# Expert loops of a two-layer DiT: row gathers six experts ahead, gate and up weights on their own semaphores

## The diff under test

GpSimd issues the gathers of experts 0 to 5 first and then alternates scatter n, gather n+6. The gate and up loads of an expert signal `gu_in`, the down load `d_in`. SyncE issues gate and up after `gu_done` of the expert four before, and down after its `y_done`. TensorE waits for `gu_in` before the gate and up products and for `d_in` before the down product. The four slots of `W` and of `xg` stay.

```diff
--- before.py
+++ after.py
@@ -1059,7 +1059,8 @@
 
         r.y_out = m.sem(f"{L}_y_out")
         r.h_turned, r.h_out = m.sem(f"{L}_h_turned"), m.sem(f"{L}_h_out")
-        r.w_in = [m.sem(f"{L}_w_in{s}") for s in range(UNROLL)]
+        r.gu_in = [m.sem(f"{L}_gu_in{s}") for s in range(UNROLL)]
+        r.d_in = [m.sem(f"{L}_d_in{s}") for s in range(UNROLL)]
         r.pass_done = m.sem(f"{L}_pass_done")
         route(nc, m, io, r)
         experts(nc, m, io, r)
@@ -1076,9 +1077,9 @@
     for part in parts:
         if part < 2:
             name, w = (("gate", wg(m, s)), ("up", wu(m, s)))[part]
-            sp.dma_start(w, io[f"moe_w_{name}"][r.layer, e].rearrange("(p k) n -> p k n", p=P)).then_inc(r.w_in[s], 16)
+            sp.dma_start(w, io[f"moe_w_{name}"][r.layer, e].rearrange("(p k) n -> p k n", p=P)).then_inc(r.gu_in[s], 16)
         else:
-            sp.dma_start(wd(m, s), io["moe_w_down"][r.layer, e].rearrange("(k p) n -> p k n", p=P)).then_inc(r.w_in[s], 16)
+            sp.dma_start(wd(m, s), io["moe_w_down"][r.layer, e].rearrange("(k p) n -> p k n", p=P)).then_inc(r.d_in[s], 16)
 
 
 def route(nc, m, io, r):
@@ -1339,7 +1340,6 @@
         y = sb("y", [P, 2, D])
 
         q = m.sem
-        w_in = r.w_in
         hf_done, y_done, gu_done, x_turned, y_out, pass_done = r.hf_done, r.y_done, r.gu_done, r.x_turned, r.y_out, r.pass_done
         h_turned, h_out = r.h_turned, r.h_out
         scattered = [q(f"{L}e_scattered{i}") for i in range(2)]
@@ -1378,8 +1378,11 @@
                 with sp.Fori(1, npass * GI) as g:
                     for s in range(UNROLL):
 
+
+                        sp.wait_ge(gu_done, g * UNROLL + s - 1)
+                        expert_load(sp, m, io, r, (g % GI) * UNROLL + s, s, (0, 1))
                         sp.wait_ge(y_done, g * UNROLL + s - 1)
-                        expert_load(sp, m, io, r, (g % GI) * UNROLL + s, s)
+                        expert_load(sp, m, io, r, (g % GI) * UNROLL + s, s, (2,))
 
             @block.tensor
             def _(pe):
@@ -1419,7 +1422,7 @@
                             mm.then_inc(gu_done, 1)
 
                         g = n // UNROLL if isinstance(n, int) else n[0]
-                        pe.wait_ge(w_in[s], (b * GI + g + 1) * 48)
+                        pe.wait_ge(r.gu_in[s], (b * GI + g + 1) * 32)
                         pe.wait_ge(x_turned, b * NE + at(n) + 1)
                         pe.wait_ge(hf_done, b * NE + at(n) + 1)
                         count = size_of(n)
@@ -1429,6 +1432,7 @@
                             chunks(False)
 
                     def down(n, s):
+                        pe.wait_ge(r.d_in[s], (b * GI + (n // UNROLL if isinstance(n, int) else n[0]) + 1) * 16)
                         pe.wait_ge(h_out, b * NE + at(n) + 3)
                         pe.wait_ge(y_out, b * NE + at(n) + 1)
                         count = size_of(n)
@@ -1593,18 +1597,18 @@
                         pool.sem_inc(pool_steps, 1)
                         by_size(g, s, scatter_rows)
 
-                    for s in range(UNROLL):
-                        gather(0, s)
-                    scatter(0, 0)
-                    with pool.Fori(1, GI) as i:
+
+                    AHEAD = UNROLL + 2
+                    for n in range(AHEAD):
+                        gather(n // UNROLL, n % UNROLL)
+                    with pool.Fori(0, GI - 2) as i:
                         for s in range(UNROLL):
-                            gather(i, s)
-                            if s < UNROLL - 1:
-                                scatter(i - 1, s + 1)
-                            else:
-                                scatter(i, 0)
-                    for s in range(1, UNROLL):
-                        scatter(GI - 1, s)
+                            scatter(i, s)
+                            gather(i + (s + AHEAD) // UNROLL, (s + AHEAD) % UNROLL)
+                    for n in range(NE - 2 * UNROLL, NE):
+                        scatter(n // UNROLL, n % UNROLL)
+                        if n + AHEAD < NE:
+                            gather((n + AHEAD) // UNROLL, (n + AHEAD) % UNROLL)
 
                     for i in range(2):
                         pool.wait_ge(scattered[i], (b * (NE // 2) + NE // 2) * 16)
```

## The computation

```python
N_EXPERTS = 64; TOP_K = 6; EXPERT_FF = 256; D_MODEL = 1024

def swiglu(x, w_gate, w_up, w_down):
    return (jax.nn.silu(x @ w_gate) * (x @ w_up)) @ w_down

def moe_ffn(h, ...):
    ...
    top_e = lax.top_k(jnp.where(expert_mask, biased, -jnp.inf), TOP_K)[1]
    ...
    xb = h[row_tok].reshape(n_blocks, MOE_BLOCK, dm)
    yb = lax.map(lambda a: swiglu(a[0], w_gate[a[1]], w_up[a[1]], w_down[a[1]]), (xb, block_e))
    routed = jnp.zeros((n_tok, dm), jnp.float32).at[row_tok].add(
        yb.reshape(n_rows, dm).astype(jnp.float32) * row_gate[:, None])
```

## The kernel as it stood

| | |
|---|---|
| median of 3 runs | 2123.42 us |
| profiled execution, its time | 2114.24 us |
| its span | 2112.5 us |
| TensorE matmul busy | 1483.2 us (70%) |
| VectorE busy | 899.8 us (43%) |
| ScalarE busy | 418.7 us (20%) |
| GpSimd busy | 363.4 us (17%) |
| transfers on the hardware queue q1 | 519.57 MB, 64.3% of 16 engines' span |
| indirect transfers, queue q0 | 37.90 MB, 5.4% |
| read from and written to HBM | 273 GB/s over the span |

### Profiler output for the unedited kernel

One profiled execution on the slowest core, in us unless ns is written; L12 is line 12 of the kernel. 1 busy time (PEld: TensorE's weight loads), 2 busy tenths in 40 slices (PEclk: granted clock), 3 DMA queues, 4 the chain that ended last, 5 costly groups with the idle time before them and its releaser, 6 DMA issues. The chain is left out here.

```text
span 2112.5 us, 27265 instructions
## 1 busy us (share of the span) xinstructions
PE 1483.2 (70%) x7058; PEld 715.6 (34%) x7059; DVE 899.8 (43%) x1848; ACT 418.7 (20%) x839; POOL 363.4 (17%) x598
## 2 busy tenths in 40 slices
PE   4877988476778666766721999875666777777770
PEld 1322434233334333323311554533333333333330
DVE  1696015344553444443418120824444344444343
ACT  3021211121112122212102001720222222122211
POOL 0110001422122222212100000003222222222210
PEclk9889998788989888978865999988888888888885
DMA  9735727199798999979727410026999999899954
GB/s 346 273 116 199 255 89 308 57 341 378 290 342 316 366 373 370 351 284 344 267 101 292 178 69 31 1 97 241 356 369 356 361 357 371 339 376 357 351 210 154
DMA packets 124129, 561.53 MB, mean 266 GB/s; under 512 B 19600, under 2 KB 20896, under 8 KB 84654
## 3 DMA queue, kind: packets, MB, share of 16 engines
q1 hardware_dynamic: 103030, 519.57, 64.3%
q0 software_dynamic: 19200, 37.90, 5.4%
q10 hardware_dynamic: 1848, 3.43, 0.5%
HBM read 545.52 MB, written 32.10 MB: 273 GB/s over the span
## 5 line engine op out<-in xcount | busy, mean ns | idle before, releaser
L1391 PE MATMUL ps<-W,moe1e_xT 128*64 128x256 f32 x1984 | 278.5, 430 | 167.7 <-DVE moe1e_hf L1488 141.3
L1470 DVE STREAM_TRANSPOSE moe0e_xT<-moe_xg 32x256 f32<-32x256 f32 x616 | 268.1, 435 | 297.5 <-issue 278.7
L1470 DVE STREAM_TRANSPOSE moe1e_xT<-moe_xg 32x256 f32<-32x256 f32 x528 | 229.7, 435 | 269.8 <-issue 224.6
L1391 PE MATMUL ps<-W,moe0e_xT 128*64 128x256 f32 x1632 | 224.2, 423 | 129.7 <-DVE moe0e_hf L1488 103.3
L1391 PEld LDWEIGHTS ps<-W,moe1e_xT 128*64 128x64 f32 x1984 | 151.7, 154 | 292.7 <-issue 248.8
L1391 PEld LDWEIGHTS ps<-W,moe0e_xT 128*64 128x64 f32 x1632 | 122.2, 151 | 230.9 <-issue 194.1
L1394 PE MATMUL ps<-W,moe0e_xT 128*128 128x512 f32 x208 | 110.4, 681 | 71.9 <-DVE moe0e_hf L1488 67.0
L1438 PE MATMUL ps<-W,moe1e_hfT 128*64 128x512 f32 x496 | 117.4, 594 | 3.0 <-ACT moe1e_hfT L1516 3.0
L555 PE MATMUL ps<-hT,W 128*128 128x512 f32 x192 | 97.4, 654 | 5.0 <-PEq L162 5.0
L1438 PE MATMUL ps<-W,moe0e_hfT 128*64 128x512 f32 x408 | 96.9, 595 | 0.0
L733 DVE SCALAR_TENSOR_TENSOR mix_mixT<-mix_apad,mix_pcol,mix_mixT 128x512 f32<-128x512 f32 x120 | 93.8, 781 | 4.3
(11 more groups left out here) (312 smaller groups left out, 1639.6 us busy)
## 6 DMA issues: line engine op xcount, KB each, us to landing
W<-in_moe_w_gate SPq DMA_DIRECT2D x128, 1024.0 KB, 8.2
W<-in_moe_w_up SPq DMA_DIRECT2D x128, 1024.0 KB, 10.6
W<-in_moe_w_down SPq DMA_DIRECT2D x128, 1024.0 KB, 13.8
W<-in_ada_w SPq DMA_DIRECT2D x48, 1024.0 KB, 6.5
W<-y_scratch SPq DMA_DIRECT2D x18, 1024.0 KB, 14.1
W<-in_da_w_qkv SPq DMA_DIRECT2D x6, 2048.0 KB, 14.7
W<-in_cf_w_in SPq DMA_DIRECT2D x3, 2048.0 KB, 23.2
W<-in_cf_w_out SPq DMA_DIRECT2D x1, 4096.0 KB, 12.9
```

The lines of the kernel that those rows point to most:

```text
L1391: mm = pe.matmul(up_bank(s)[j * SMALL:(j + 1) * SMALL, :, 0:P], xT[:, s % 2, k, 0:SMALL], up_weights(s, k)[:, :, j * P:(j + 1) * P], start ...
L1470: last = dve.transpose(xT[p * BLK:(p + 1) * BLK, s % 2, :, t * BLK:(t + 1) * BLK], xg[t * BLK:(t + 1) * BLK, s, :].rearrange("t (k p) -> t ...
```

## A guess before measuring

Weight transfers were taken to set the pace in both expert loops, losing time to pauses; at a steady 375 GB/s 113 us would go, a third was kept, leaving 74 us and a forecast of 2049 us, range 2018 to 2088.

## On the chip

Run time went down by 5.9%.

The changed kernel takes 1998.14 us (median of 4 runs, 1995.37 to 2001.97), against 2124.36 us for the kernel before (4 runs, 2117.82 to 2126.53): ratio 0.9412, 95% interval 0.9383 to 0.9441. It is 126 us faster; forecast were 2049 us, with a range of 2018 to 2088. Timed again later it took 1998.62 us, ratio 0.9452 (0.9396 to 0.9509). Its profiled execution has a span of 2000.2 us. TensorE's mean granted clock is 0.846 of full speed in the profile before and 0.874 after, but its matmul busy time is 1483.2 and 1488.5 us, so the gain is not work that ran faster.

What follows compares the result with a forecast made beforehand.

Steps and rivals of the forecast that it cites:

- rows that were gathered too late: Both expert loops: late gathers delay VectorE's turn, TensorE and slot release, so weight transfers pause; gathers go two experts earlier.
- the stall that was read: Layer 0, gather issued at 609.50 us: TensorE idles 12.45 us until 628.04; would start about 11 us earlier.
- Deeper weight loads as the other half: Both loops: gate and up loads issued one expert earlier put 2 MB, some 5.6 us, more in flight.
- the two layer ends: End of each layer's loop: the first gate product need not wait for the down weights, about 3 us each.
- The steady rate: Both expert loops: weight transfers without pauses would hold 375 GB/s, against averages of 335 in layer 0 and 346 in layer 1.
- the forecast's own sum: Slices at 375 GB/s: layer 0's 212 MB in 566 us instead of 634, layer 1's 201 MB 535 instead of 581.
- A third kept by starts, ends and large experts: Both loops: a third of the 113 us sum stays lost there, leaving a gain of 74 us.
- The way to a slower kernel: Both loops: fuller queue delays gathers and scatters, ScalarE waits for output buffers each expert; about 2140 us, chance of slower 0.03.

## Afterwards

### Why the direction was right and the size was not

**What cost the time: rows that were gathered too late. Right.** Before, an expert's gather went out only after the scatter of the expert four before. The forecast read from one stall that VectorE then waited for the rows, held up the product of the hidden values behind the turn, and so TensorE and the release of the weight slots, until the weight transfers ran dry. One link reads differently: by the kernel's waits TensorE needed the turned rows themselves, not the hidden values behind them. With the gathers moved alone, the weight loads left as they were, the kernel took 2018.39 us instead of 2111.98, a ratio of 0.9552, and VectorE's idle time ahead of the turns fell from 567.3 to 155.3 us. That is the main cause, 93.6 us of about 116. In the full change TensorE's idle time ahead of the gate and up products fell by 119.4 us, as much as both loops became shorter (116.5). At the stall that was read, TensorE's wait went from 12.45 to 3.12 us; about 11 us less had been expected, 9.3 came. The forecast said that smaller stalls recur, but not how regularly: in the middle of layer 1 every third expert stalled TensorE, because the way from the down product of one expert over its scatter, the gather queued behind it, the turn and the next products took 27.4 us and passed three experts, 9.1 us for each.

**Deeper weight loads as the other half. Right, and smaller.** With the loads split and the gathers left late, the kernel took 2090.28 us instead of 2111.98 (0.9900), and VectorE's idle time stayed at 576.2 us. The forecast called this half 5.6 us more of transfers in flight and gave it no price of its own. Taking the earlier issue of gate and up out of the full change cost 15.8 us. Taking TensorE's separate wait for the down weights out cost 5.3 us, about the 6 us expected for the two layer ends, but there the intervals overlap.

**The steady rate: sized too low.** The forecast set 375 GB/s as what transfers without pauses would keep up, from the fullest slices of layer 0. Full slices after the change average 377 GB/s in layer 0 but 386 in layer 1. With these rates the forecast's own sum, 212.4 MB and 200.8 MB, would give 563 and 521 us instead of 634 and 581, 131 us less rather than 113. Layer 1 has two experts with over 64 rows where layer 0 has 13 (32 and 208 of the matmuls that experts with over 64 rows use for gate and up, 16 to an expert), so less of its traffic is gathered and scattered rows: 11.2 of 192.8 MB in its ten full slices, against 21.1 of 188.6 MB in those of layer 0. That the rows make the difference in rate is argued, not shown. The slices of 52.8 us before mixed pauses with pace even where they looked full; single windows of 25 us already moved 393 and 397 GB/s. The Trainium skill, HBM Reference, Specifications (TRN2), says that a core that streams alone measures about 425 GB/s. The traces are near that where weights move alone: with the loads split and the gathers left late, 435 GB/s over the 3.75 us after a pause (581.25 to 585 us). No slice of 50 us, with row transfers in between, is over 406.

**A third kept by starts, ends and large experts: this step failed.** The forecast took two thirds of its sum of 113 us and left a third as lost to the ends of the loops and to large experts. It was an allowance with no row behind it. The loops became 116.5 us shorter between the two profiled executions, 89% of the 131 us, so that about a tenth was kept. Nor were large experts what kept it; they gave most for their number: 15 of the 128 experts account for 60.6 of the 119.4 us by which TensorE's idle time fell. The slices of layer 0 in which large experts come close together had fallen to 284 and 290 GB/s before; after the change no full slice of that layer is under 350 GB/s. A large expert keeps TensorE about 7.3 us for gate and up and 3.6 us for down, against 8.3 us for its 3.15 MB at 377 GB/s, but such experts are few in a row, and after them TensorE can catch up at 5.7 us an expert, the distance of its down products in layer 1 when nothing is missing. From 550 to 600 us of the changed kernel, with large experts close together, TensorE is 94% busy and the transfers still move 384 GB/s. Of the 42 us between the 74 forecast and the 116.5 of the loops, the allowance accounts for (0.89 - 0.67) x 131 = 29 us and the rate for two thirds of 18, 12 us. The change measured 126.2 us faster at first and 116.4 us when it was timed again; the changed kernel took the same (1998.14 and 1998.62 us), the kernel before 2124.36 and 2114.97, so about 10 us of the first figure are spread of the kernel before.

**The way to a slower kernel: did not happen.** A fuller weight queue was feared to delay gathers and scatters until ScalarE waits for the output buffers at each expert. A down load now lands 21.5 us after its issue instead of 13.8, and an up load 25.5 instead of 10.6, but gathers take what they took. The DMA issues of the kernel before and then of the changed one, median us to landing:

```profile
moe_xg<-h_scratch,moe0e_ig POOLq DMA_INDIRECT x64, 7.2
...
moe_xg<-h_scratch,moe1e_ig POOLq DMA_INDIRECT x64, 6.2
```

```profile
moe_xg<-h_scratch,moe0e_ig POOLq DMA_INDIRECT x64, 7.4
...
moe_xg<-h_scratch,moe1e_ig POOLq DMA_INDIRECT x64, 6.2
```

The scatters land no later either (7.1 and 6.1 us before, 6.7 and 6.0 after), and ScalarE waited for one four times in the whole profile, 10.4 us in all.

The Trainium skill, DMA: Bandwidth & Descriptors, SWDGE vs HWDGE vs iDMA, states that transfers issued by GpSimd and those issued by SyncE feed different internal queues of a DMA engine, which takes turns between them. The 7.2 against 7.4 us and 6.2 against 6.2 us agree with that.

**What bounds the loops now.** The transfers: in windows of 25 us inside the two loops, away from their ends, the DMA engines are at least 93% busy, while TensorE is busy 75 to 94% in windows of 50 us. More lead for the gathers has nothing left to bring: five experts ahead instead of six gave 2000.05 against 1998.62 us. The round of 27.4 us that set the pace of layer 1 before passes four experts with five ahead and five with six; by that estimate it asks for 6.9 or 5.5 us an expert, less than the 8.2 us of its weights at 386 GB/s.

### What to carry to other kernels

When the transfers are the bound and yet show pauses, look for who releases their buffers late, and follow that chain back to what it waited for. Here it was a small gather queued in program order behind a scatter; moving it two experts earlier, with the same buffers, was worth 93.6 us, all extra depth for the large loads 21.7 us. Where a loop stalls in a regular beat, add up one round of the chain and divide by the experts it passes: if that is more than the transfers of one expert take, the chain sets the pace and not the transfers. For the size of such a gain take bytes over a rate that the loop can hold, for each stage by itself, and subtract only what rows show to stay. Here the fullest slices of about 50 us gave 113 us where the loops gained 116.5; the fullest windows of 25 us (393 and 397 GB/s) would have given 169, too much.

### What was not expected of the hardware

- With one core of the chip at work, its mean rate in the middle of layer 1 reached 406 GB/s over 50 us (1550 to 1600 us of the changed kernel), with rows gathered and scattered in between; the fullest page slice of a loop before was 378.
- Putting nearly 15 us more queueing on a weight load (up: 10.6 to 25.5 us) left the gathers' landing time where it was.
- The lead that a gather of up to 128 rows needs is short: in the changed kernel its landing took at most 10.3 us, and one expert more of lead, 8.8 to 9.5 us by the length of the loops over 64, was enough.
- TensorE came out of a stall at a lower clock: behind the wait of 12.45 us its first eight gate and up records took 6.39 us at a granted clock of 0.56 of full speed (628 to 634.2 us), near the lower level of 1.2 GHz, and the next eight 3.60 us at 1.00.
